# Two heads per step in the attention loops of a two-block transformer kernel, and three edits at stage entries

## The chip, the cores and the metric

The kernel runs on one core of a Trainium2 chip (trn2). The metric is device time in microseconds (us) of one execution, lower is better. Engines are called by the profile's short names: PE is TensorE (PEld its weight loads), DVE is VectorE, ACT is ScalarE, POOL is GpSimd, SP is SyncE. SP issues the DMAs that bring weights into a ring of four 2 MB slots.

## The reference, cut to what matters

Two blocks of two layers each are computed in float32. The first has 256 tokens `x` and 256 context tokens, windowed attention with 8 heads of 64 and a sink, a mixer, and a mixture of 32 experts. The second has two attentions of 8 heads of 64 (windowed with a sink, and forgetting attention), a state-space mixer and a cross attention of 4 heads of 256 to a memory.

```python
# first block, one attention (window_attention; the context tokens alike)
s = concat([q @ k_window.T, q @ k_ctx.T]) * 64 ** -0.5      # masked
p = softmax(concat([sink, s]))[..., 1:]
o = p @ concat([v_window, v_ctx])
# then x = layer_norm(ALPHA * x + g1 * (o @ w_out)); y = hier_moe(x * (1 + sc2) + sh2, ...)
# second block: sliding_window_attention and forgetting_attention have the same shape
o = softmax(q @ k.T * 64 ** -0.5 + mask_or_decay) @ v
```

## The kernel before, in words

Five engine programs are written out by hand and meet only through semaphores. Every engine works its own list in order.

**Attention.** A unit is one head of one tile of 128 queries. The first block has 32 units in layer 0 (tiles of `x`: 512 keys, tiles of the context: 256 keys) and 16 in layer 1 (512 keys). The second block has, in each of its two layers, 16 units of window attention and 16 of forgetting attention, with 128 keys for the first query tile and 256 for the second. For each unit

- PE multiplies queries with keys into one of two score banks (`gqa_score`, L538; `fox_score`, L1053). The operands are 64 rows high; even heads lie in partitions 0 to 63 and odd heads in 64 to 127.
- DVE adds the mask, takes the maximum and tells ACT (`nm_ready`), then does "extra" work of the layer.
- ACT takes the exponential (L1454) into `sbuf_p` and tells PE (`p_ready`).
- PE turns the weights (transposes, `turn`, L493), ACT copies the turned weights out of PSUM (`copy_turned`, L1441), and PE multiplies them with the values (L529).

PE's list has, for unit i: `turn` of i, the score of i+2, `fill(i)`, then a wait for the copy, then the weighted sum of i. A fill is a piece of other work of the layer: half or whole projections (L664, L968, L982), or 64 small matmuls with modulation weights from the ring (`ada`, L554).

ACT's list is not part of the change; it is this loop, in this order:

```python
for i, (n, h) in enumerate(units):          # ScalarE, L1450
    act.wait_ge(nm_ready, T["nm"])
    A(sbuf_p[:, i % 2, 0:nk], ..., ACT.Exp, ...).then_inc(p_ready, 1)
    ...
    if serve: serve(i)                       # Gelu, Sqrt or decay exponentials
    copy_turned(sbuf_pT[:, i % 2, 0:nkc(n), :], nkc(n))   # waits for PE's turn of i
```

**The ring.** A slot is filled again when its tile has been used. In the first block's attention the tile `cx` is used up in fill 16 (layer 0) or fill 9 (layer 1); SP's queue waits for it before it issues the `ada` tiles of fills 19 to 31 or 11 to 13.

**Experts.** After routing PE turns the first block of 128 tokens (`turn_block(0)`, L801). ACT and DVE copy it to `xs_lo` and `xs_hi`, ACT reads the expert's offset and copies its tokens to `xgT` (`expert_tokens`, L1567 and L1568), and PE starts expert 0 (L835). DVE meanwhile makes the output table in seven parts.

**Entry of the second block.** DVE ends the last normalisation row tile by row tile (`combine`, `affine`). PE makes the memory values (L948) and turns row tile 0 of the stream (L493). ACT's list has: the square root of row tile 0 and of row tile 1 (`root_of_row`), each after a copy of memory values, then the last copy and its DMA, then the weighting of row tile 0 (`weighted`, L1640). PE's first projection (L968, 280 columns) needs the latter.

**Entry of the kernel.** SP issues four `ada` tiles, the constants, `x`, `ctx`, then the tile of the key and value projection. PE waits for both `x` and `ctx` before it turns the first row tile.

Of the kernel before, what the change touches and what calls it, by code (L numbers as in the profile page):

```python
# [23 lines left out]
P = 128  # L24
D = 1024
DC = D // P
DEPTH = 2
# [82 lines left out]
def program(nc, d, ctx):  # L110
# [229 lines left out]
    c_in, x_in = sem("c_in"), sem("x_in")  # L340
# [109 lines left out]
    def _(pe):  # L450
# [57 lines left out]
        def attention(units, score, values, nkc, hw, fill=None):  # L508

            per = 512 // hw  # L510
            for i in range(min(2, len(units))):
                score(*units[i])
            bank = None
            for i, (n, h) in enumerate(units):
                if fill and i == 0:
                    fill(0)
                need("p", p_ready)
                turn([sbuf_p[:, i % 2, k * P:(k + 1) * P] for k in range(nkc(n))])
                turned = T["tp"]
                if i + 2 < len(units):  # L520
                    score(*units[i + 2])
                if fill and i > 0:
                    fill(i)
                pe.wait_ge(tp_free, turned)
                if h % per == 0:
                    bank = av_bank()
                o = (h % per) * hw
                for k in range(nkc(n)):
                    last = mm(bank[:, o:o + hw], sbuf_pT[:, i % 2, k, :], values(n, h, k),  # L529
                              start=(k == 0), stop=(k == nkc(n) - 1))  # L530
                if h % per == per - 1:
                    last.then_inc(av_full, 1)

# [8 lines left out]
        for l in range(DEPTH):  # L542
# [21 lines left out]
            if l == 0:  # L564
                pe.wait_ge(c_ready, 1)
                for j in range(4):
                    ada(g + j)
                pe.wait_ge(const_in, 16)
                turn_mod_columns()
                g += 4  # L570
                pe.wait_ge(x_in, 32)
# [35 lines left out]
            if l == 0:  # L607
                turn_stream(0)
                for t in range(4):
                    if t + 1 < 4:  # L610
                        turn_stream(t + 1)
                        pe.wait_ge(tp_free, T["tp"] - 2)
                    else:
                        pe.wait_ge(tp_free, T["tp"])
                    keys_values(t)
                release(kv_at)
                for t in range(nt):
                    queries(t)
                    if t == 0:
                        pe.wait_ge(mem_norm, 1)  # L620
                        nc.tensor.transpose(tp_bank()[:, 0:80], nmem_rows,
                                            ident[0:80, 0:80]).then_inc(tp_full, 1)
                    else:
                        turn_memory(t - 1)
                release(q_at)
                for t in range(nt):
                    gates_in(t)
                    if t == 0:
                        turn_memory(3)
                    else:  # L630
                        turn_qk(t - 1)
            else:
                turn_stream(0)
                pe.wait_ge(tp_free, T["tp"])
                keys_values(0)
                queries(0)
                turn_stream(1)
                gates_in(0)
                pe.wait_ge(tp_free, T["tp"])
                keys_values(1)  # L640
                queries(1)
                release(q_at)
                turn_stream(2)
                gates_in(1)
                turn_stream(3)
                pe.wait_ge(tp_free, T["tp"] - 2)
                keys_values(2)
                pe.wait_ge(tp_free, T["tp"])
                keys_values(3)
                release(kv_at)  # L650
# [195 lines left out]
            def expert(u, i, peeled):  # L846
# [13 lines left out]
                pe.wait_ge(m_xc, i * UNROLL + (B0 + l + u + 1))  # L860

# [97 lines left out]
        for l in range(DEPTH):  # L959
# [214 lines left out]
            def turn_attended(t):  # L1174

                need("h", h_ready)
                for c in (0, 4):
# [6 lines left out]
                      lambda i: turn_attended(0) if i == 6 else None)  # L1184
# [13 lines left out]
    def _(sp_):  # L1198
# [14 lines left out]
        for l in range(DEPTH):  # L1213
# [4 lines left out]
            if l == 0:  # L1218
# [3 lines left out]
                sp_.dma_start(S[:, 2:4, :], d["ctx"].rearrange("(t p) n -> p t n", p=P)).then_inc(x_in, 16)  # L1222
# [209 lines left out]
    def _(act):  # L1432
# [32 lines left out]

        def root_of_row(t):
# [3 lines left out]
        for l in range(DEPTH):  # L1470
# [104 lines left out]

            take_block(0)
            blocks_taken(1)
            act.wait_ge(plan_ready, l + 1)
            expert_tokens(0, slice(0, 1), m_xc)
# [39 lines left out]
            root_of_row(1)  # L1619
            values_out(3)  # L1620
            act.wait_ge(sc_free, T["sc"])
            act.dma_start(kv_d[l][:, 2048:4096], values).then_inc(kv_out, 16)

# [11 lines left out]
        def weighted(out, c, t, k, l):  # L1635

            T["tp"] += 1
            act.wait_ge(tp_full, T["tp"])
            for i in range(4):
                last = A(hT16[:, out + c + i, t * P:(t + 1) * P], tpb(T["tp"] - 1)[:, i * P:(i + 1) * P], ACT.Copy,  # L1640
                         scale=wcol[:, k, l, c + i:c + i + 1])
            last.then_inc(tp_free, 1)

        def weighted_stream(t, k, n, l):

            for c in (0, 4):
                weighted(0, c, t, k, l)
# [26 lines left out]
        for l in range(DEPTH):  # L1674
            for t in range(NX):
                weighted_stream(t, 0, 0, l)
            for t in range(NX):
# [3 lines left out]
                      lambda i: sums_to_memory(l) if i == 12 else None)  # L1681
# [31 lines left out]
    def _(dve):  # L1713
# [202 lines left out]
        for l in range(DEPTH):  # L1916
# [462 lines left out]
            done()  # L2379

# [17 lines left out]

            take_block(0)
# [369 lines left out]
```

## Time and profile before

| | us |
|---|---|
| median of 3 runs | 2381.55 |
| fastest and slowest of them | 2375.36, 2384.82 |
| the profiled execution: device time | 2384.37 |
| the profiled execution: span from first to last instruction | 2382.6 |

The profile gives times from the span's start. The views used are a timeline (instructions in order of time, neighbours of one kind merged), a table of busy times by stretch (group 1 shows layer 0's attention, layer 0's experts and a forgetting attention), the chain of work that ended last, and the list of DMA issues. In a timeline a float32 matmul is two instructions, so "x2" is one 64-row score; the ends of matmuls are modelled, their starts are recorded.

### The profile page before, as it was taken

Reading aid. Unit: us, or ns where it says so; the run is one execution under the profiler, and the core shown is the slowest. Engines: PE = TensorE matmul, PEld = TensorE weight load, DVE = VectorE, ACT = ScalarE, POOL = GpSimd, SP = SyncE. Lnnn points to the kernel's source line nnn. Section 1 sums busy time; section 2 is a strip of 40 time slices with the busy share of each in tenths; the row PEclk is TensorE's granted clock in tenths of the full one; section 3 lists DMA queues with packets and bytes.
Section 4 is the critical chain, followed back from the end, with each engine's and each line's share of the span. In section 5 each row is a group of like instructions: output and inputs, shape, how many; then the busy total and the mean of one; then the engine's idle time right before and its main releaser. Section 6 shows DMA issues by size and latency. Waiting matters only on the chain.

```text
span 2382.6 us, 30155 instructions
## 1 busy us (share of the span) xinstructions
PE 2118.2 (89%) x11971; PEld 1248.2 (52%) x11972; DVE 786.5 (33%) x1832; ACT 468.5 (20%) x1061; POOL 189.9 (8%) x240
## 2 busy tenths in 40 slices
PE   6999998789887888998877878788999999999998
PEld 4556565444443334756433434344775575775574
DVE  1354574111111106546211111114456412456513
ACT  2132202111111111421211111111123112112212
POOL 1000002101111110000111111111000000000000
PEclk7999999899999999999999999998999999999999
DMA  9234649999999994476999999995343333342230
GB/s 363 106 124 183 287 150 353 423 387 396 395 427 427 425 391 155 186 301 225 415 424 425 424 425 424 426 386 233 142 160 112 108 148 130 142 160 107 106 138 22
DMA packets 62728, 640.95 MB, mean 269 GB/s; under 512 B 15852, under 2 KB 16276, under 8 KB 24096
## 3 DMA queue, kind: packets, MB, share of 16 engines
q1 hardware_dynamic: 41584, 588.39, 60.1%
q0 software_dynamic: 19984, 44.74, 5.3%
q10 hardware_dynamic: 1056, 6.37, 0.7%
q8 instruction: 73, 1.20, 0.2%
q14 instruction: 31, 0.25, 0.0%
HBM read 622.50 MB, written 44.17 MB: 280 GB/s over the span
## 4 chain that ended last, share of the span: by engine, by line
PE 71%; DMA 20%; DVE 5%; ACT 3%; issue 2%; SPq 0%; ACTq 0%; POOL 0%; POOLq 0%; DVEq 0%
PE ps L835 18%; DMA ring<-in_moe 16%; PE ps L968 10%; PE ps L505 9%; PE ps L982 6%; PE ps L1081 5%; PE ps L493 3%; PE ps L664 3%; PE ps L529 2%; PE ps L1153 2%; PE ps L841 2%; PE ps L538 2%; DVE scr L1739 2%; PE ps L740 2%; DMA ring<-in_denseA 2%
## 5 line engine op out<-in xcount | busy, mean ns | idle before, releaser
L835 PE MATMUL ps<-ring,scr 128*64 128x256 f32 (+1 forms) x4800 | 699.5, 448 | 108.4 <-DMA ring<-in_moe 55.1
L835 PEld LDWEIGHTS ps<-ring,scr 128*64 128x64 f32 x4800 | 350.5, 142 | 436.4 <-issue 183.6
L968 PE MATMUL ps<-ring,hT 128*128 128x512 f32 (+1 forms) x576 | 246.2, 579 | 6.6 <-ACT hT L1640 6.6
L1739 DVE TENSOR_TENSOR scr<-ps,scr 128x512 f32<-128x512 f32 (+3 forms) x98 | 54.7, 558 | 507.2 <-PE ps L835 415.0
L505 PE MATMUL ps<-ring,hT 128*128 128x512 f32 (+1 forms) x512 | 203.2, 556 | 8.3 <-ACT hT L1484 7.7
L2397 DVE COPY scr<-ps 128x1024 f32<-128x1024 f32 x64 | 78.4, 1225 | 378.2 <-PE ps L835 343.1
L1369 POOL DMA_INDIRECT ys_scratch<-scr,ytab x128 | 125.1, 977 | 844.0 <-DVE scr L2397 809.9
L968 PEld LDWEIGHTS ps<-ring,hT 128*128 128x128 f32 x576 | 107.7, 192 | 121.9 <-issue 111.6
L1441 ACT ACTIVATE scr<-ps 128x256 f32<-128x256 f32 (+2 forms) x168 | 71.3, 436 | 455.6 <-PE ps L493 455.5
L505 PEld LDWEIGHTS ps<-ring,hT 128*128 128x128 f32 x512 | 98.6, 196 | 103.1 <-issue 91.0
L982 PE MATMUL ps<-hT,ring 128*128 128x256 f32 x640 | 150.6, 390 | 0.0
L982 PEld LDWEIGHTS ps<-hT,ring 128*128 128x128 f32 x640 | 120.6, 193 | 20.4 <-issue 2.4
L1594 ACT ACTIVATE scr<-ps 128x512 f32<-128x512 f32 x56 | 33.5, 597 | 492.5 <-PE ps L835 443.9
L529 PEld LDWEIGHTS ps<-scr 128*128 128x128 f32 x512 | 72.2, 192 | 32.3 <-issue 23.6
L1573 ACT ACTIVATE scr<-ps 128x512 f32<-128x512 f32 x64 | 38.2, 597 | 247.6 <-PE ps L891 221.0
L1454 ACT ACTIVATE scr<-scr,small 128x256 f32<-128x256 f32 (+2 forms) x128 | 67.6, 528 | 46.1 <-DVE small L1743 36.7
L529 PE MATMUL ps<-scr 128*128 128x64 f32 x512 | 73.1, 271 | 3.8 <-ACT scr L1441 3.2
L554 PE MATMUL ps<-ring,small 128*32 128x128 f32 x1536 | 54.4, 302 | 23.2 <-DMA ring<-in_denseA 23.2
L891 PE MATMUL ps<-cst,scr 64*128 64x64 f32 x240 | 20.5, 247 | 60.1 <-DVE scr L1739 60.1
L493 PE MATMUL ps<-cst,scr 128*128 128x128 f32 x332 | 60.9, 280 | 8.7 <-ACT scr L1454 6.5
L664 PE MATMUL ps<-hT,ring 128*128 128x512 f32 (+1 forms) x192 | 66.7, 495 | 0.0
L554 PEld LDWEIGHTS ps<-ring,small 128*32 128x32 f32 x1536 | 46.6, 121 | 36.4 <-issue 18.6
(328 smaller groups left out, 2108.1 us busy)
## 6 DMA issues: line engine op xcount, KB each, us to landing
ring<-in_moe SPq DMA_DIRECT2D x192, 2048.0 KB, 15.2
ring<-in_denseB SPq DMA_DIRECT2D x48, 2048.0 KB, 7.7
ring<-in_denseA SPq DMA_DIRECT2D x36, 2048.0 KB, 15.4
scr<-ys_scratch POOLq DMA_DIRECT2D x6, 1024.0 KB, 6.2
modB<-mod_scratch POOLq DMA_DIRECT2D x10, 512.0 KB, 12.1
ring<-kv_scratch SPq DMA_DIRECT2D x2, 2048.0 KB, 8.2
tok_scratch<-hb POOLq DMA_DIRECT2D x6, 512.0 KB, 2.9
memT_scratch<-modB ACTq DMA_DIRECT2D x2, 1024.0 KB, 6.7
```

What stands on the lines that cost most here:

```text
L493: last = nc.tensor.transpose(bank[:, i * P:(i + 1) * P], c, ident)
L505: last = mm(bank[:, 0:cols], lhs(c), w(c), start=(c == 0), stop=(c == n - 1))
L529: last = mm(bank[:, o:o + hw], sbuf_pT[:, i % 2, k, :], values(n, h, k), start=(k == 0), stop=(k == nkc(n) - 1))
L554: last = mm(bank[32 * q:32 * q + 32, 0:P], cact32[:, c, :], w[:, c, q * P:(q + 1) * P], start=(c == 0), stop=(c == DC - 1))
L664: last = mm(T["open"][:, 0:tok], w[:, c, off:off + P], hT8[:, c, 0:tok], start=(c == 0), stop=(c == DC - 1))
L835: last = mm(out, lhs(c)[:, 0:64], w(c)[:, half * q:half * (q + 1)], start=(c == 0), stop=(c == n - 1))
L968: last = mm(T["open"][:, 0:cols], hT16[:, c, t * P:(t + 1) * P], w[:, c, 0:cols], start=(c == 0), stop=(c == DC - 1))
L982: last = mm(T["open"][:, q * 256:(q + 1) * 256], w[:, c, m * P:(m + 1) * P], hT16[:, c, :], start=(c == 0), stop=(c == DC - 1))
L1081: last = mm(bank, lhs(c), w[:, c, :], start=(c == 0), stop=(c == DC - 1))
L1369: pool.indirect_dma_start(halves, bass.IndirectOffsetOnAxis(ap=ytab[:, h, b:b + 1], axis=0), y[:, h * 512:(h + 1) * 512], None, bounds_che ...
L1739: return V.tensor_tensor(out, a, b, op)
L2397: V.tensor_copy(ysb[:, p, :].rearrange("p (n x) -> p n x", n=2), ps[:, 6:8, :]).then_inc(m_ye, 1)
```

## The change

PE's attention loop takes two units at a time: both turns, both next scores next to each other, both fills, both weighted sums. The cross attention keeps one unit at a time (`step=1`). ACT's copy of the summed decays moves from unit 12 to 13, as PE now makes them after the turn of 13. The three edits at entries: PE waits for `x` alone and for `ctx` before row tile 2; the first expert's tokens go from PSUM straight to `xgT`, half by ACT (after a new semaphore `cols_clear` from DVE) and half by DVE (`cols_dve`); and at the second block's entry ACT weights row tile 0 before it takes the square root of row tile 1.

```diff
+            def turn_weights(i):
                 need("p", p_ready)
-                turn([sbuf_p[:, i % 2, k * P:(k + 1) * P] for k in range(nkc(n))])
-                turned = T["tp"]
-                if i + 2 < len(units):
-                    score(*units[i + 2])
-                if fill and i > 0:
-                    fill(i)
-                pe.wait_ge(tp_free, turned)
+                turn([sbuf_p[:, i % 2, k * P:(k + 1) * P] for k in range(nkc(units[i][0]))])
...
+            if fill:
+                fill(0)
+            for i in range(0, len(units), step):
+                group = range(i, i + step)
+                for k in group:
+                    turn_weights(k)
+                turned = T["tp"]
+                for k in group:
+                    if k + 2 < len(units):
+                        score(*units[k + 2])
+                for k in group:
+                    if fill and k > 0:
+                        fill(k)
+                for k in group:
+                    pe.wait_ge(tp_free, turned - (i + step - 1 - k))
+                    weigh(k)
...
-                pe.wait_ge(x_in, 32)
+                pe.wait_ge(x_in, 16)
...
+                        if t + 1 == 2:
+                            pe.wait_ge(ctx_in, 16)
...
                 pe.wait_ge(m_xc, i * UNROLL + (B0 + l + u + 1))
+                if peeled and u == 0:
+                    pe.wait_ge(cols_dve, l + 1)
...
+            act.wait_ge(cols_clear, l + 1)
+            act.wait_ge(rows_T, 2 * K0 + 1)
+            A(xgT[:, 0, 0:4, :], ps[:, block_banks(0)[0], :].rearrange("p (c x) -> p c x", c=4),
+              ACT.Copy).then_inc(m_xc, 1)
             take_block(0)
-            blocks_taken(1)
             act.wait_ge(plan_ready, l + 1)
-            expert_tokens(0, slice(0, 1), m_xc)
...
             root_of_row(0)
             values_out(2)
-            root_of_row(1)
+            if l < DEPTH - 1:
+                root_of_row(1)
             values_out(3)
             act.wait_ge(sc_free, T["sc"])
             act.dma_start(kv_d[l][:, 2048:4096], values).then_inc(kv_out, 16)
+            if l == DEPTH - 1:
+                for c in (0, 4):
+                    weighted(0, c, 0, 0, 0)
+                root_of_row(1)
...
-                      lambda i: sums_to_memory(l) if i == 12 else None)
+                      lambda i: sums_to_memory(l) if i == 13 else None)
...
+            tell(V.tensor_copy(mx[:, 1:2], mx[:, 0:1]), cols_clear)
...
+            dve.wait_ge(rows_T, 2 * K0 + 2)
+            V.tensor_copy(xgT[:, 0, 4:8, :],
+                          ps[:, block_banks(0)[1], :].rearrange("p (c x) -> p c x", c=4)).then_inc(cols_dve, 1)
             take_block(0)
```

## Rows read from the trace of the kernel before

**Rows 1.** Busy by stretch: us, PE, PEld, DVE, ACT, POOL; PEclk, DMA share, GB/s.

```profile
117.00:207.00 90.00, 89.26 (x645) 52.03 (x644) 42.07 (x106) 31.43 (x61) 2.31 (x4) 1.00 0.20 83
470.00:890.00 420.00, 354.30 (x2123) 173.07 (x2120) 51.06 (x53) 61.73 (x105) 52.71 (x55) 0.95 0.98 409
1761.00:1837.00 76.00, 74.59 (x276) 46.58 (x277) 51.18 (x150) 18.47 (x59) 0.00 (x0) 0.98 0.30 111
```

**Rows 2.** Timeline of PE, first block's attention, layer 0: start us, us, instruction.

```profile
118.37 1.13 PE L538 MATMUL ps<-scr 64*128 64x512 f32 x4 [0.74 <-ACT scr L1441]
119.43 3.70 PE L664 MATMUL ps<-hT,ring 128*128 128x512 f32 x8
122.97 0.60 PE L493 MATMUL ps<-cst,scr 128*128 128x128 f32 x4
123.50 1.12 PE L538 MATMUL ps<-scr 64*128 64x512 f32 x2
124.55 0.66 PE L529 MATMUL ps<-scr 128*128 128x64 f32 x4
```

**Rows 3.** Timeline of ACT in the same stretch.

```profile
123.61 0.60 ACT L1441 ACTIVATE scr<-ps 128x512 f32<-128x512 f32 x1 [1.27 <-PE ps L493]
124.71 0.19 ACT L1454 ACTIVATION_READ_ACCUMULATOR scr<-scr,small 128x1 f32 x1
...
132.72 1.28 ACT L1454 ACT_TABLE_LOAD   x1
```

**Rows 4.** Timelines of PE and ACT, window attention of the second block: 128 keys.

```profile
1699.19 0.28 PE L493 MATMUL ps<-cst,scr 128*128 128x128 f32 x1
1699.40 0.48 PE L538 MATMUL ps<-scr 64*128 64x128 f32 x2
1699.81 0.92 PE L982 MATMUL ps<-hT,ring 128*128 128x256 f32 x3
...
1699.97 0.19 ACT L1454 ACTIVATION_READ_ACCUMULATOR scr<-scr,small 128x1 f32 x1
```

**Rows 5.** The same with 256 keys.

```profile
1721.36 0.39 PE L493 MATMUL ps<-cst,scr 128*128 128x128 f32 x2
1721.68 0.70 PE L538 MATMUL ps<-scr 64*128 64x256 f32 x2
1722.30 0.40 PE L1024 MATMUL ps<-small,cst 128*128 128x16 f32 x2
...
1722.46 0.19 ACT L1454 ACTIVATION_READ_ACCUMULATOR scr<-scr,small 128x1 f32 x1
```

**Rows 6.** Chain that ended last, after `cx` is used, layers 0 and 1.

```profile
211.05 7.54 DMA ring<-in_denseA
...
1017.67 8.56 DMA ring<-in_denseA
```

**Rows 7.** Timeline at the entry of layer 0's experts.

```profile
369.41 0.69 DVE L2384 COPY scr<-ps 128x512 f32<-128x512 f32 x1 [0.79 <-PE ps L801]
...
372.64 0.69 PE L835 MATMUL ps<-ring,scr 128*64 128x256 f32 x2 [3.33 <-ACT scr L1568]
```

**Rows 8.** Stretches at expert entries, layers 0 and 1: us, PE, PEclk, DMA, GB/s.

```profile
374.00:384.00 10.00, 10.00 (x76) 0.79 0.86 312
1126.00:1134.00 8.00, 8.00 (x60) 0.80 0.69 236
```

**Rows 9.** Timelines of PE and ACT at the second block's entry.

```profile
1643.31 1.04 PE L493 MATMUL ps<-cst,S 128*128 128x128 f32 x8
...
1648.69 2.18 ACT L1640 ACTIVATE hT<-ps,small 128x128 f32<-128x128 f32 x8 [0.42 <-ACT hb L1530]
...
1650.92 5.98 PE L968 MATMUL ps<-ring,hT 128*128 128x280 f32 x16 [6.58 <-ACT hT L1640]
```

**Rows 10.** DMA issues from 13.0 to 14.0 us: count, size, us to landing; PE's projection.

```profile
ring<-in_denseA SPq DMA_DIRECT2D x1, 2048.0 KB, 26.3
...
39.54 1.19 PE L505 MATMUL ps<-ring,hT 128*128 128x512 f32 x1 [0.95 <-ACT hT L1484]
```

More of the change, by code:

```diff
@@ L339, in program @@
     par_in = sem("par_in")
-    c_in, x_in = sem("c_in"), sem("x_in")
+    c_in, x_in, ctx_in = sem("c_in"), sem("x_in"), sem("ctx_in")
+    cols_clear, cols_dve = sem("cols_clear"), sem("cols_dve")
     bias_first, bias_rest = sem("bias_first"), sem("bias_rest")
@@ L506, in rows_times, with attention @@
             last.then_inc(acc_full, 1)
-        def attention(units, score, values, nkc, hw, fill=None):
+        def attention(units, score, values, nkc, hw, fill=None, step=2):
             per = 512 // hw
@@ L512, in attention, with weigh @@
                 score(*units[i])
[L513 to L516, printed above, removed]
+            T["bank"] = None
+            def turn_weights(i):
                 need("p", p_ready)
-                turn([sbuf_p[:, i % 2, k * P:(k + 1) * P] for k in range(nkc(n))])
-                turned = T["tp"]
-                if i + 2 < len(units):
-                    score(*units[i + 2])
-                if fill and i > 0:
-                    fill(i)
-                pe.wait_ge(tp_free, turned)
+                turn([sbuf_p[:, i % 2, k * P:(k + 1) * P] for k in range(nkc(units[i][0]))])
+            def weigh(i):
+                n, h = units[i]
                 if h % per == 0:
-                    bank = av_bank()
+                    T["bank"] = av_bank()
                 o = (h % per) * hw
                 for k in range(nkc(n)):
-                    last = mm(bank[:, o:o + hw], sbuf_pT[:, i % 2, k, :], values(n, h, k),
+                    last = mm(T["bank"][:, o:o + hw], sbuf_pT[:, i % 2, k, :], values(n, h, k),
                               start=(k == 0), stop=(k == nkc(n) - 1))
@@ L1183, in _ @@
                       lambda n, h, k: vm[:, k, h * 256:(h + 1) * 256], lambda n: 2, 256,
-                      lambda i: turn_attended(0) if i == 6 else None)
+                      lambda i: turn_attended(0) if i == 6 else None, step=1)
             released[g + 2] = (av_full, T["av"])
@@ L1221, in _ @@
                 sp_.dma_start(S[:, 0:2, :], d["x"].rearrange("(t p) n -> p t n", p=P)).then_inc(x_in, 16)
-                sp_.dma_start(S[:, 2:4, :], d["ctx"].rearrange("(t p) n -> p t n", p=P)).then_inc(x_in, 16)
+                sp_.dma_start(S[:, 2:4, :], d["ctx"].rearrange("(t p) n -> p t n", p=P)).then_inc(ctx_in, 16)
                 dense(lambda i: tiles[4 + i], 2, baseA[l] + 4)
@@ L1464, in attention, with weighted @@
                 for_dve(lambda: A(esk, esk, ACT.Exp))
+        def weighted(out, c, t, k, l):
+            T["tp"] += 1
+            act.wait_ge(tp_full, T["tp"])
+            for i in range(4):
+                last = A(hT16[:, out + c + i, t * P:(t + 1) * P], tpb(T["tp"] - 1)[:, i * P:(i + 1) * P], ACT.Copy,
+                         scale=wcol[:, k, l, c + i:c + i + 1])
+            last.then_inc(tp_free, 1)
         def root_of_row(t):
@@ L1633, in root @@
             for_dve(lambda: A(nrm[:, k, t:t + 1], nrm[:, k, t:t + 1], ACT.Sqrt))
[L1635 to L1642, printed above, removed]
         def weighted_stream(t, k, n, l):
-            for c in (0, 4):
+            for c in (0, 4) if (k, l, t) != (0, 0, 0) else ():
                 weighted(0, c, t, k, l)
```

## The prediction

> **What bounds the kernel now.** I read the busy times by stretch first. In layer 0's attention PE is busy 89.26 of 90 us at the full clock while the DMAs are at 0.20; in a forgetting attention it is 74.59 of 76; beside the experts the DMAs are at 0.98 and PE waits for weights [rows 1]. So attention is PE's, and the experts are the DMAs'. The chain of waits gives the exception: after `cx` is used up, the chain waits 7.54 and 8.56 us for the next tile [rows 6], and the tiles of the later fills stand in the same queue. What PE does after `cx` in layer 0 is therefore hidden up to the last tile, what it does before `cx` moves everything behind it. The timelines then show a unit piece by piece. The attention's stretches are followed by PE's projections or by the experts' weight stream, which starts when PE releases slots, so a shift at the end of an attention is a shift of the whole.
>
> **Scores side by side: the gain.** The trace holds one such pair already, at each attention's start: two 512-key scores (x4) start at 118.37 and the next matmul at 119.43, 1.06 us; a lone score starts at 123.50 and the next matmul at 124.55, 1.05 us [rows 2]. A pair costs what one score costs. Lone ones cost 0.41 us with 128 keys [rows 4] and 0.62 with 256 [rows 5], both from start to next start, the change of tile height included. Each pair saves one of these: about 1.03, 0.41 and 0.62.
>
> The Trainium skill (TensorE: Matmul & The Clock Gate, Part 3) has a measured table in which four 32-row tiles gain 3.07 times rather than four. As an estimate from that page, a pair would cost 1.3 singles, and the sum below would grow by some 12 us. The rows of this kernel show the pair at the price of one, and I go by them.
>
> **The two turns: the cost.** Now the second turn of a pair stands right behind the first on PE and waits for the second exponential. ACT's list has the copy of the first head's turned weights ahead of that exponential, and the copy waits for the first turn. Before, a score and a fill stood between the turns and hid this. So every pair has a new chain: turn, copy, exponential, turn. Its length is in the rows. With 512 keys: turn at 122.97, copy at 123.61, the next head's exponential done (its accumulator read) at 124.71 + 0.19 = 124.90 [rows 2, 3]. With 0.05 for the semaphore, an estimate, the second turn can start 1.98 after the first, where the turn alone takes 0.53 (122.97 to 123.50). The hole is 1.45 us. With 128 keys: 1699.19 to 1700.16 + 0.05, less the turn's 0.21, is 0.81 [rows 4]. With 256: 1721.36 to 1722.65 + 0.05, less 0.32, is 1.02 [rows 5]. Queued behind the waiting turn on PE are both scores, both fills and both weighted sums; DVE waits for the scores. In each shape the hole is 0.40 us more than the saving.
>
> **Sum over the attentions.** *Layer 0 of the first block, up to fill 16.* Seven pairs at 1.45 - 1.03 = 0.42 are 2.9; the pair (14, 15) has 256-key scores to pair, 1.45 - 0.62 = 0.8; at fill 16 the pair (16, 17) has paid its hole of 1.0 and turn 17 (0.3 [rows 5]), the scores 18 and 19 costing what 18 cost. That is 5.1. ACT also loads its table anew (1.28) before the exponential that follows Gelu in unit 2 and Sqrt in unit 6 [rows 3]; both are the second exponential of a pair, so 2.6 us that were hidden are in the hole. Behind `cx` only one extra weighted sum is left, 0.3. Layer 0: +8.0.
>
> *Layer 1.* Five pairs up to fill 9 are 2.1, Sqrt in unit 2 is 1.3, and weighted sum 8 now comes after fill 9 (0.8 less, an estimate: four of its eight passes take up to 0.66 [rows 2]): +2.5. Behind that, the tile wait of 8.56 hides the work up to fill 11; then two holes of 1.45 with one saving of 1.03, a weighted sum more: +2.0. Layer 1: +4.5.
>
> *Second block, each of four attentions.* Three pairs of 128 keys at +0.4 (the first is nearer 0.3, since its second turn had to wait already), the fourth has 256-key scores to pair, 0.81 - 0.62 = 0.2; three pairs of 256 at 0.4; the last has no scores, 1.0. That is 3.5, and 14.0 for four. Attentions together: +26.5. The bounds: with the holes as long but no table load exposed and layer 1's tail hidden, 22; with another 0.1 us of semaphores for each of 56 pairs, 32.
>
> **Experts' entry.** PE starts 372.64 [rows 7]. Afterwards it needs ACT's copy from the first bank and DVE's from the second, which at 369.41 + 0.69 ends at 370.10: 2.5 us earlier. PE's earlier start is worth only what the DMAs lost in waiting for its slot. They moved 312 GB/s for 10 us where the stage has 409: 2.4 us lost; in layer 1 236 for 8 us: 3.4 us [rows 1, 8]. I take 2.0 and 3.0, as some restart delay stays; bounds 0 and 5.8 in all. The table's parts on DVE move back by one copy (0.69 [rows 7]) and are hidden by expert 0's matmuls; without that cover they cost as much.
>
> **Second block's entry.** The square root of row tile 1 kept the weighting of row tile 0 until 1648.69, though its turn began at 1643.31 and lasted 1.04 [rows 9]. The last copy of memory values and its DMA issue now stand ahead of it, for which I allow 1.0 us from the end of PE's memory matmuls (a copy of 512 columns is 0.60 [rows 3], a DMA issue and semaphores are the rest, an estimate), so it starts at 1644.4, ends 2.2 later, and PE projects at 1646.6 instead of 1650.92: 4.3 us. That projection's 16 passes took 5.98 us; at the rate of L664 (3.70 for 8 passes of 512 columns [rows 2], so 0.25 for 280) they take 4.0. If the shorter pause of 2.3 us doesn't slow PE, 2.0 more. I take 6.5, bounds 4.3 and 6.5. The square root is asked for by DVE only later, so ACT isn't late for it.
>
> **Kernel's entry.** Nothing. The key and value tile is issued between 13 and 14 us and lands 26.3 later, at about 39.4, and PE projects at 39.54 [rows 10]: PE waits for that tile with or without `ctx`. If it didn't, one DMA of 1 MB, 2.5 us at 409 GB/s [rows 1], would be the gain. The moved copy of decay sums stands behind a turn whose next follower on PE is two fills away; nothing.
>
> **The sum.** 26.5 - 5.0 - 6.5 - 0 = +15.0 us. The profiled execution took 2384.37, 2.8 over the median of 2381.55, and would take 2399; on the median I say 2397. With the bounds (22 - 5.8 - 6.5 - 2.5 = +7 and 32 - 0 - 4.3 = +28) the forecast's own range is 2389 to 2410. Runs spread from 2375 to 2385, so half a per cent (12 us) is about what can be told from no change; 2393.5 is its upper edge.
>
> **Rivals.**
>
> *The hole is covered.* If ACT had the second exponential done when the first head is turned, the pairs would only save: up to `cx` 7.8 in layer 0, some 6 in layer 1, 3.7 in each of four attentions, 29, and with the entries 40: 2341, faster. For it: DVE delivers both maxima well before, 42.07 us busy of 90 [rows 1]. Against: the list of ACT, and the copy ahead of the exponential in every unit [rows 3]. It decides if the exponential starts before the copy. 0.07.
>
> *Holes and entries nearly cancel.* Table loads fall outside the holes, layer 1's tail is hidden, the entries bring their full bound: +5 to +11, 2387 to 2392, within half a per cent. All terms are small against the runs' spread, so this is not remote. 0.25.
>
> *DVE becomes the bound.* With two scores at once DVE gets its work in one lump and idles while PE turns. In forgetting attention it is busy 51.18 of 76 us [rows 1], 6.4 us a pair of some 9.5, but more in the second query tile. If there it filled the pair, PE's serial piece (1.34 to the second turn, 0.32, 0.62: 2.3 us) would come on top in 4 pairs of 2 layers: 18 more, 2415. 0.05. The Trainium skill (TensorEngine Tiling (Array Packing), PSUM Bottleneck) warns of just this, that packing speeds the array but not the emptying of PSUM. By it the holes would move from ACT to DVE; the busy times leave a third of DVE free.
>
> *The pair doesn't run side by side in mid-loop*, where a turn precedes it: the savings (7.8, 5, 15) go, 2425. Against: [rows 2]. 0.03.
>
> My forecast, 0.60. Faster by over 0.5%: 0.08; within: 0.27 (the second rival and a little of the forecast); slower: 0.65. The range that leaves out no more than 2 in 10 reaches into the second rival: 2388 to 2412.
>
> **What would show it.** In the profile after: scores in mid-loop as one x4 group of about 1.1 us; PE idle before every second turn of a pair, released by ACT L1454, about 1.45, 1.0 and 0.8 us by shape, 56 times, and 2.7 in units 3 and 7 of layer 0; fills at the same length; the tile wait after `cx` as long as before; expert 0 starting about 0.9 us after the last transpose; the second block's first projection 2.3 us after its turn. The forecast is wrong if the idle time before the second turn is small, if that idle time brings PE's clock down in the fills (1.00 and 0.98 now [rows 1]), or if DVE ends the waits instead of ACT.

## The result, and the profile after

The changed kernel takes 2410.34 us (median of 4 runs, 2404.55 to 2416.17) against 2380.88 (median of 4, 2375.36 to 2384.82): 1.0128 times the time before, 95% interval 1.0107 to 1.0149, or +29.5 us. It is slower, as forecast, and inside the range of 2388 to 2412, but by twice the +15 of the sum. The profiled executions differ by 31.8 us (2416.17 and 2384.37). One run of one experiment below (the table loads moved) took 3256.34 us where the other three took 2403 to 2406, and is left out of its median.

The page of each kernel has one row for the turns of attention weights. After the bar stand the busy time, the mean of one in ns, and the idle time before them with what ended it. First before, then after:

```profile
L493 PE MATMUL ps<-cst,scr 128*128 128x128 f32 x332 | 60.9, 280 | 8.7 <-ACT scr L1454 6.5
```

```profile
L494 PE MATMUL ps<-cst,scr 128*128 128x128 f32 x332 | 64.3, 291 | 73.9 <-ACT scr L1474 71.7
```

PE waits 65.2 us more ahead of its turns, and what ends nearly all of it is ScalarE's exponential (L1474). The prediction's holes (1.45, 1.02 and 0.81 us in 56 pairs, with three table loads) add up to 64.5. That the two agree so well is partly chance. In PE's timeline the holes without a table load are 1.39, 0.96 or 0.75 us, 0.06 less than forecast, but for four that are longer: 1.59 and 1.81 us in layer 0, and 2.21 us in the first pair of each forgetting attention. In those, ScalarE's exponential itself had waited for VectorE. PE's timeline of the changed kernel in layer 0 shows them and what stands behind them (start, length, instructions; in brackets the idle time before and what ended it):

```profile
125.19 0.66 PE L494 MATMUL ps<-cst,scr 128*128 128x128 f32 x4 [1.39 <-ACT scr L1474]
125.77 1.13 PE L554 MATMUL ps<-scr 64*128 64x512 f32 x4
...
135.58 0.66 PE L494 MATMUL ps<-cst,scr 128*128 128x128 f32 x4 [2.87 <-ACT scr L1474]
136.17 1.44 PE L554 MATMUL ps<-scr 64*128 64x512 f32 x4
137.53 3.26 PE L570 MATMUL ps<-ring,small 128*32 128x128 f32 x64
```

The first hole is 1.39 us (1.45 in the prediction, from [rows 2, 3]). The one with the table load behind Gelu is 2.87 (2.73). Behind that one the two scores take 1.44 instead of 1.13, and a pass of 64 matmuls 3.26. The chain of waits of the changed kernel shows the order inside a pair (start, length, piece), and then the release of the tile behind `cx`:

```profile
146.16 0.46 PE ps L494 x4
146.64 0.60 ACT scr L1461
147.24 0.71 ACT scr L1474 x2
...
147.99 0.65 PE ps L494 x4
148.64 1.06 PE ps L554 x4
...
158.24 1.28 ACT L1474
159.54 0.82 ACT scr L1474 x2
...
160.40 0.83 PE ps L494 x4
161.24 2.01 PE ps L554 x4
...
224.50 7.68 DMA ring<-in_denseA
```

Turn, copy (L1461), exponential (L1474), turn: the chain that the prediction drew from [rows 2, 3]. At 148.64 the pair of scores costs 1.06 us, as one did; at 161.24, behind the table load of the square root, it costs 2.01. The tile wait behind `cx` is 7.68 us at 224.50; in [rows 6] it was 7.54 at 211.05. The windows of the same stretches give PE's clock (columns: the stretch, its length, busy time of PE, its weight loads, VectorE, ScalarE and GpSimd, granted clock, DMA share, GB/s):

```profile
136.00:140.00 4.00, 4.00 (x55) 2.59 (x56) 1.75 (x4) 1.02 (x2) 0.00 (x0) 0.61 0.02 4
...
158.00:162.00 4.00, 1.60 (x6) 0.94 (x8) 0.00 (x0) 2.92 (x5) 1.17 (x2) 0.84 1.02 438
...
172.00:180.00 8.00, 6.61 (x83) 4.07 (x83) 3.96 (x11) 2.57 (x6) 0.00 (x0) 0.79 0.06 20
180.00:225.00 45.00, 39.88 (x291) 24.16 (x290) 15.85 (x40) 10.11 (x27) 0.00 (x0) 1.00 0.00 1
```

Before, this attention ran at 1.00 [rows 1]. Now the granted clock is 0.61, 0.84 and 0.79 in three stretches behind holes; 0.61 over four us is near 0.5, the lower of its two levels (1.2 of 2.4 GHz). From 180 us on it is 1.00 again, though each pair still has its hole there (1.39 us at 196, 0.96 at 219).

In the second block the holes are there and the clock is not touched (1.00 and 0.98 in windows of 80 us; the 0.98 comes from a dip at the start of each forgetting attention, 0.91 over 20 us, which the kernel before has as well). A pair with 128 keys, in the chain, answers to [rows 4]:

```profile
1712.08 0.13 PE ps L494
...
1712.23 0.28 ACT scr L1461
1712.51 0.39 ACT scr L1474 x2
...
1712.94 0.33 PE ps L494
1713.27 0.42 PE ps L554 x4
```

The second turn starts 0.73 us after the first has ended; 0.81 was forecast. The pair of scores takes 0.42.

The entries. At the experts of layer 0 PE now waits for VectorE's copy alone (compare [rows 7]):

```profile
386.94 0.69 DVE L2428 COPY scr<-ps 128x512 f32<-128x512 f32 x1 [0.60 <-PE ps L819]
...
388.20 6.05 PE L853 MATMUL ps<-ring,scr 128*64 128x256 f32 x54 [1.36 <-DVE scr L2428]
```

It waits 1.36 us behind its last turn where it waited 3.33 (about 0.9 was forecast). In ten us at the start of the experts the DMAs move 395 GB/s (312 before), in layer 1 377 over 8 us (236) [rows 8]. At the second block's entry (compare [rows 9]):

```profile
1663.77 1.04 PE L494 MATMUL ps<-cst,S 128*128 128x128 f32 x8
...
1664.99 2.18 ACT L1491 ACTIVATE hT<-ps,small 128x128 f32<-128x128 f32 x8 [0.42 <-PE ps L494]
...
1667.22 4.04 PE L988 MATMUL ps<-ring,hT 128*128 128x280 f32 x16 [2.41 <-ACT hT L1491]
...
1673.53 1.09 PE L494 MATMUL ps<-cst,S 128*128 128x128 f32 x8 [2.27 <-DVE S L1766]
```

The projection starts 2.41 us after the turn and takes 4.04, as forecast (2.3 and 4.0), but then PE waits 2.27 us for row tile 1, which VectorE has only now. At the kernel's entry PE's first turn of the stream starts at 31.23 instead of 33.30, but its wait ahead of the first projection grows from 0.95 to 2.57 us: the projection starts at 39.10 instead of 39.54 [rows 10], about when its tile lands (issued between 13 and 14 us, 26.0 us to landing), and the first scores at 118.60 instead of 118.37 [rows 2].

Read off the two chains at the same pieces of work, 31.5 of the 31.8 us come from these stretches:

| Stretch | Forecast | Chains |
|---|---|---|
| Layer 0 attention up to the tile wait | +7.7 | +13.2 |
| Layer 0, behind it up to the next projections | +0.3 | +4.1 |
| Layer 0 from there to layer 1's first projection (experts) | -2.0 | -3.3 |
| Layer 1 attention up to its tile wait | +2.5 | +5.2 |
| Layer 1, behind it | +2.0 | +5.1 |
| Experts of layer 1 | -3.0 | -2.7 |
| Second block's entry | -6.5 | -5.1 |
| Second block's four attentions | +14.0 | +15.0 |

### The profile page after: what moved, and what is told of

Read it like the earlier page. It is cut to its first block, busy times and chain, and to the rows that moved or that the text cites. A ratio compares the mean times of both kernels' runs of the same rounds, so it can differ in the third digit from the quotient of the medians.

```text
span 2414.3 us, 30152 instructions
## 1 busy us (share of the span) xinstructions
PE 2093.7 (87%) x11971; PEld 1237.6 (51%) x11972; DVE 787.3 (33%) x1836; ACT 472.4 (20%) x1059; POOL 189.9 (8%) x240
## 4 chain that ended last, share of the span: by engine, by line
PE 68%; DMA 20%; DVE 5%; ACT 5%; issue 2%; SPq 0%; POOL 0%; POOLq 0%; DVEq 0%; ACTq 0%
PE ps L853 17%; DMA ring<-in_moe 16%; PE ps L988 10%; PE ps L506 9%; PE ps L1002 6%; PE ps L1101 5%; PE ps L494 3%; PE ps L682 3%; PE ps L528 3%; PE ps L1173 2%; PE ps L859 2%; PE ps L758 2%; DVE scr L1766 2%; PE ps L570 1%; ACT scr L1474 1%
## 5 line engine op out<-in xcount | busy, mean ns | idle before, releaser
L506 PE MATMUL ps<-ring,hT 128*128 128x512 f32 (+1 forms) x512 | 204.4, 558 | 10.7 <-ACT hT L1513 10.2
L1461 ACT ACTIVATE scr<-ps 128x256 f32<-128x256 f32 (+2 forms) x168 | 71.3, 436 | 370.6 <-PE ps L494 370.5
L494 PE MATMUL ps<-cst,scr 128*128 128x128 f32 x332 | 64.3, 291 | 73.9 <-ACT scr L1474 71.7
L1474 ACT ACTIVATE scr<-scr,small 128x256 f32<-128x256 f32 (+2 forms) x128 | 67.9, 530 | 143.3 <-DVE small L1771 72.5
L494 PEld LDWEIGHTS ps<-cst,scr 128*128 128x128 f32 x332 | 40.0, 151 | 94.9 <-ACT scr L1474 88.9
L528 PEld LDWEIGHTS ps<-scr 128*128 128x128 f32 x512 | 67.2, 197 | 13.8 <-issue 12.6
L1766 DVE TENSOR_TENSOR scr<-ps,cst 128x256 f32<-128x256 f32 (+2 forms) x96 | 32.8, 341 | 108.6 <-PE ps L554 85.4
```

The costliest lines, as they stand in the source:

```text
L494: last = nc.tensor.transpose(bank[:, i * P:(i + 1) * P], c, ident)
L506: last = mm(bank[:, 0:cols], lhs(c), w(c), start=(c == 0), stop=(c == n - 1))
L528: last = mm(T["bank"][:, o:o + hw], sbuf_pT[:, i % 2, k, :], values(n, h, k), start=(k == 0), stop=(k == nkc(n) - 1))
L1474: A(sbuf_p[:, i % 2, 0:nk], sbuf_s[:, i % 2, 0:nk], ACT.Exp, bias=nm[:, n, h:h + 1], accum_out=rsum[:, n, h:h + 1]).then_inc(p_ready, 1)
L1766: return V.tensor_tensor(out, a, b, op)
```

## The experiments

All are held against the time of the kernel before in the same comparison, whose median lay between 2378.5 and 2380.9.

**ScalarE takes both exponentials first.** One edit, in ScalarE's list alone; the memory attention, which is not paired, keeps its order:

```
-  for i: exp(i); serve(i); copy_turned(i); after(i)
+  for each pair: exp(i); exp(i+1); copy_turned(i); copy_turned(i+1)
+                 serve(i); serve(i+1); after(i); after(i+1)
```

> ScalarE's list in the three paired attentions of each block takes both exponentials of a pair first, then both copies of turned weights; all else as in the changed kernel. Theory (the hole is ScalarE's copy standing ahead of the second exponential; it costs 1.45, 1.02 and 0.81 us a pair, brings PE's clock down in the first block, and hides the saving of one score a pair): PE's idle time before the turns falls from 73.9 us to under 15, the scores (x4) still take about 1.1 us, and the pairs now save what was worked out, 29 us in all; with the three entries at -11 (measured in the changed kernel's chain: -3.3, -2.7, -5.1) the time is about 2345, between 2338 and 2358. Rival A (the pair itself is late: VectorE has not delivered the second maximum, so the second exponential cannot start earlier): idle time before turns stays above 45 us, named by VectorE, time above 2390. Rival B (the extra time lies in the slower clock and the tails whatever the holes do): PE's granted clock from 158 to 180 us stays under 0.9 and the time stays above 2375.

Measured: 2341.58 us, 0.9849 times before (0.9829 to 0.9868). Run again later: 2344.41, 0.9846 (0.9830 to 0.9863). The page's row of turns, then a row of the windows, and PE's groups of scores by shape with half the time of before, 18.1 us where a lone order has 31 to 34:

```profile
L494 PE MATMUL ps<-cst,scr 128*128 128x128 f32 x332 | 54.8, 280 | 21.7 <-ACT scr L1477 19.5
...
158.00:180.00 22.00, 22.00 (x224) 14.90 (x223) 10.91 (x28) 6.34 (x15) 1.14 (x2) 1.00 0.30 126
...
L554 PE MATMUL ps<-scr 64*128 64x512 f32 x64 | 18.1, 641 | 1.2 <-ACT scr L1461 1.2
```

So 68.8 us, by the medians, come from the order of one engine's list. The edit moves more than the copy: `serve` (Gelu, the square root, the decays), with the table loads that it brings, also goes behind both exponentials. The next but one experiment leaves ScalarE's list alone, and the one with the table loads moved puts these at a few us. The clock is at 1.00 from 158 to 180 us once PE no longer pauses there. Idle time before the turns was to fall under 15 and is 21.7: a smaller wait is left, which the experiments with VectorE's work below take up.

**The entries alone.** Attention by one head at a time (`step=1`, and the sums' copy back at unit 12), the rest as changed.

> Attention by one head at a time as before the change (turn, score, fill, weighted sum), with the three edits at stage entries kept. Theory: the entries are worth what the chain of the changed kernel showed, 3.3 + 2.7 at the experts and 5.1 at the second block, nothing at the kernel's entry: -11, so about 2370 (2365 to 2375). By the prediction's terms it would be -11.5. Rival (the gain at the entries was only time given back that the pairs had lost, as the weights of the next stage had been loaded meanwhile): -4 or less, 2377 to 2381.

Measured: 2368.41 us, 0.9963 (0.9946 to 0.9980), 10.9 less than before; idle time before the turns is 8.7 again. The entries keep their gain. The pairs without holes are worth 26.8 us more (2341.58), the pairs with holes cost 41.9.

**A fill between the two turns.** PE's order changes, ScalarE's list stays as changed:

```
-  turn(i); turn(i+1); score(i+2); score(i+3); fill(i); fill(i+1)
+  turn(i); fill(i); turn(i+1); score(i+2); score(i+3); fill(i+1)
```

> PE's order in a pair becomes turn, fill, turn, two scores, fill, two weighted sums; ScalarE's list is that of the changed kernel (copy ahead of the second exponential). Theory: the first fill (1.9 to 3.6 us in the first block) hides copy and second exponential, so the hole goes from every pair that has a fill, and stays where there is none (unit pair 18 of layer 0 and pairs after unit 14 of layer 1, one of 1.0 to 1.45 us each) and, for about half, at the Gelu pair: 2345 to 2362. Rival A (VectorE is the one that is late, as the scores of the next pair now start later by one fill): PE's idle time before the first turn of a pair rises to over 1 us each, time above 2375. Rival B (the hole is not the cause): no change from the changed kernel, 2405 to 2415.

Measured: 2341.89 us, 0.9845 (0.9825 to 0.9864), a little below the 2345 to 2362 expected. The page's row of turns:

```profile
L494 PE MATMUL ps<-cst,scr 128*128 128x128 f32 x332 | 62.4, 285 | 25.9 <-ACT scr L1475 23.6
```

Idle before the turns is 25.9 us (73.9 in the changed kernel). Copy and exponential are as long as before, but PE now has work beside them. Two unlike edits, one in ScalarE's list and one in PE's, that have the hole in common give the same time.

**Pairs in the second block only.** `step=1` in the first block's two attentions.

> The changed kernel with the first block's two attentions back at one head at a time; the second block's four attentions stay in pairs, the entries as changed. Theory: the first block's pairs cost 27.6 us and the second block's 15.0 by the chains, independent of each other, so this loses the 27.6: about 2383 (2377 to 2389), level with the kernel before. Rival (the first block's loss is mostly given back behind it, or the second block's is a shift that comes from the first): above 2395 or below 2374.

Measured: 2385.51 us, 1.0025 (1.0014 to 1.0037). By these medians the first block's pairs cost 24.8 us and the second block's 17.1 (2385.51 - 2368.41); by the chains 27.6 and 15.0.

**PE kept busy in the hole.** In units with 512 keys PE turns the first head's weights again into the bank of the second turn:

```
   bank = tp_bank()
+  for j in range(kept):        # 8, or 16 behind a table load
+      transpose(bank[j % 4], sbuf_p[0][j % 4])
   need("p", p_ready)
   transpose(bank, sbuf_p[i % 2])
```

> The changed kernel, and PE fills the hole ahead of the second turn of each pair with 512 keys (first block) with transposes of the first head's weights into the bank that the second turn then overwrites: 8 of them (0.88 us), 16 in units 3 and 7 of layer 0 and 3 of layer 1. The holes stay, PE only isn't idle in them. Theory (PE's pauses bring its clock down): the granted clock from 158 to 180 us goes from 0.8 to 0.9 up to 1.00, and the pieces that ran long come back to their length (scores 2.01 to 1.06, the pass after the Gelu pair 3.19 to 1.89, and so on: 4.8 us up to the release of cx in layer 0, 2.1 in layer 1), 7 us in all: about 2403, between 2399 and 2407. Rival (the clock falls for another reason): granted clock and time as in the changed kernel, 2408 or more.

Measured: 2405.87 us, 1.0106 (1.0087 to 1.0125), 4.5 less than the changed kernel, with intervals that overlap; 2.5 less than expected. The chains say more: its projections behind layer 1's attention start at 1063.94, in the changed kernel at 1074.66. Of these 10.7 us, 9.5 lie in the two attentions and the rest in stretches without pairs; part of them is not seen at the end, where the profiled executions differ by 7.0. Two rows of its windows, and then of its chain the stretch where the clock fell after all:

```profile
158.00:162.00 4.00, 3.58 (x13) 1.70 (x14) 1.67 (x4) 0.96 (x3) 0.00 (x0) 1.00 0.99 424
172.00:180.00 8.00, 8.00 (x96) 5.48 (x93) 4.63 (x11) 0.87 (x3) 0.00 (x0) 1.00 0.01 3
...
214.69 0.54 PE ps L526 x2
215.23 1.15 PE ps L562 x4
```

With work in the holes the clock stays at 1.00 in the stretches that had 0.84 and 0.79, and the scores and passes have their length. It fell at 214.69 (the pair of 256-key scores takes 1.15 us instead of 0.63), behind a hole of 1.05 us that this kernel doesn't fill (256 keys).

**Table loads out of the hole.** `i == 2` and `i == 6` become 3 and 7 in layer 0, the square root's 2 becomes 3 in layer 1.

> The changed kernel; ScalarE does Gelu of layer 0 in unit 3 instead of 2, the square root in unit 7 instead of 6, and in layer 1 in unit 3 instead of 2, so that each follows the second exponential of a pair instead of standing ahead of it. Theory: the two table loads and Gelu (4.5 us in pair (2, 3)) and one table load in each of two other pairs (1.3 each) leave the holes, 7 us; if those long holes are also what brought PE's clock down behind them, up to 5 more: 2398 to 2404. Rival (a hole of 1.45 us alone is enough to bring the clock down, and VectorE then waits for Gelu instead): -3 or less, 2407 to 2411.

Measured: 2404.61 us (median of three), 1.0104 (1.0080 to 1.0128), 5.7 less than the changed kernel where 7 to 12 were expected, with intervals that overlap. Up to the tile wait it does what was said: the wait begins at 216.35 instead of 224.50, and layer 0's clock stays at 1.00 up to 180 us, though the holes of 1.4 us are still there. In layer 1 it does not. PE's timeline:

```profile
986.00 0.79 PE L494 MATMUL ps<-cst,scr 128*128 128x128 f32 x4 [1.39 <-ACT scr L1474]
986.72 2.08 PE L554 MATMUL ps<-scr 64*128 64x512 f32 x4
988.73 2.44 PE L570 MATMUL ps<-ring,small 128*32 128x128 f32 x64
```

Behind a hole of 1.39 us the scores take 2.08. So the length of the one hole doesn't decide whether the clock falls; what does is left open.

**Scores apart.** Exponentials first, but turn, turn, score, fill, score, fill:

```
   for k in group:
       score(k + 2)
-  for k in group:
       fill(k)
```

> Exponentials first, as in the first experiment (2341.6), but the two scores of a pair stand apart on PE: turn, turn, score, fill, score, fill, two weighted sums. Theory: what that kernel gains over single heads is the one score a pair that runs beside the other; apart they cost 1.03, 0.62 and 0.41 us a pair again, 25 to 29 us: 2366 to 2371, level with the entries alone. Rival (the order by pairs is itself what gains, because PE's waits for turned weights go): 2342 to 2352.

Measured: 2372.68 us, 0.9976 (0.9960 to 0.9993), 31.1 above the first experiment (25 to 29 were expected) and, within the noise, level with the entries alone. Its group of 512-key scores:

```profile
L553 PE MATMUL ps<-scr 64*128 64x512 f32 x64 | 31.4, 641 | 1.2 <-ACT scr L1460 1.2
```

31.4 us against 18.1 for the same 64 instructions. What the pairs gain is thus the score that runs beside another: one a pair at 1.03, 0.62 and 0.41 us is 34 us in all, and the two comparisons give 26.8 and 31.1.

**Gelu ahead of the copies.** As the first experiment, with `serve` right behind the two exponentials.

> Exponentials first, as in the first experiment (2341.6), and what ScalarE does for VectorE beside them (Gelu, square root, the decays) right behind the two exponentials, ahead of the two copies. Theory: there PE stood 5.0 us (145.7 to 150.7) because VectorE waited for Gelu ahead of unit 4's scores; Gelu now starts about 2 us earlier, while the copies have over 5 us until the weighted sum: 3 to 5 us less, 2336 to 2339. Rival (the copies come late instead, or VectorE is late for other reasons): 2340 to 2345.

Measured: 2346.86 us, 0.9862 (0.9842 to 0.9882); the first experiment had 2341.58 and 2344.41. That is above both ranges and no gain, and the reading behind it was wrong. The chain of the first experiment's kernel had been read as waiting for Gelu:

```profile
142.04 3.65 PE ps L682 x8
...
145.78 0.70 DVE scr L2063
...
149.83 0.82 ACT scr L1477 x2
...
150.70 0.66 PE ps L494 x4
```

VectorE starts (L2063) when PE's product ends: it waits for the product, not for Gelu. That product is a fill of the same pair, and VectorE takes it ahead of the odd head's score. Nor did PE stand for 5.0 us, as this expectation and the next have it: it works through its other fill and the weighted sums and is idle for 0.77 us ahead of the turn at 150.70. The 5.00 us are ScalarE's wait for the maximum.

**VectorE's other work behind the pair.** As the first experiment, and in VectorE's loop:

```
   maximum(i)
-  extra(i)
   maximum(i + 1)
+  extra(i)
   extra(i + 1)
```

> Exponentials first, as in the first experiment (2341.6), and VectorE does what it does beside the attention (products and rows taken from PSUM, convolution, decays) after both heads' maxima of a pair instead of after each. Reason: there VectorE stood ahead of the odd head's score waiting for a product that PE makes only behind the pair's turns (145.3 to 145.8, then 3.9 us until the second exponential; PE idle 5.0 us), and in the forgetting attention the same work sat between the two heads. Theory: PE's idle time before the turns (21.7 us) falls below 8, the time by 8 to 15 us: 2327 to 2334. Rival (VectorE is simply full there, so the work only moves): idle as before, 2339 to 2346.

Measured: 2331.80 us, 0.9793 (0.9775 to 0.9810). In the same comparison the first experiment's kernel, run again, took 2344.41:

> The first experiment's kernel again, beside the one above on one chip: 2341.6, between 2338 and 2346.

The page's row of turns, and a window over a forgetting attention:

```profile
L494 PE MATMUL ps<-cst,scr 128*128 128x128 f32 x332 | 52.2, 279 | 11.2 <-ACT scr L1477 9.0
...
1720.00:1796.00 76.00, 75.07 (x319) 50.08 (x319) 51.90 (x152) 19.66 (x62) 0.00 (x0) 1.00 0.41 160
```

Idle time before the turns falls from 21.7 to 11.2 us, not below 8 as expected. VectorE is busy 51.90 of 76 us there and PE 75.07. It was the order of VectorE's work that held PE up, not its amount. This is the fastest version of the study, 48.7 us below the kernel before.

**Each entry by itself.** Attention by one head at a time, with only the experts' entry and then only the second block's; both keep the moved load of `ctx`. Against the kernel with all entries, the first undoes

```
-            if l < DEPTH - 1:
-                root_of_row(1)
+            root_of_row(1)
             values_out(3)
...
-            if l == DEPTH - 1:
-                for c in (0, 4):
-                    weighted(0, c, 0, 0, 0)
-                root_of_row(1)
```

and the second (on ScalarE; VectorE's copy of the other half and the wait for it go too)

```
-            A(xgT[:, 0, 0:4, :], ps[:, block_banks(0)[0], :], ACT.Copy).then_inc(m_xc, 1)
             take_block(0)
+            blocks_taken(1)
             act.wait_ge(plan_ready, l + 1)
+            expert_tokens(0, slice(0, 1), m_xc)
```

> Attention by one head at a time; of the entries only the experts' (the first block's two halves copied by ScalarE and VectorE side by side) and the moved load of ctx are kept. Theory: PE starts 2.0 us earlier behind the last transpose in each layer (3.33 us idle before, 1.36 in the changed kernel), and the expert stage, which the DMAs set, is that much shorter: -4 to -6 against the kernel before, some 2374. Rival (the DMAs had nothing to gain, as other slots were free): -1 to 0.

> Attention by one head at a time; of the entries only the second block's (row tile 0 weighted ahead of row tile 1's square root) and the moved load of ctx are kept. Theory: the chain of the changed kernel showed 5.1 us there, what is left of 6.5 because PE now waits for VectorE's row tile 1: -5 against the kernel before, some 2374, and by the chain the long projection of 48 passes starts 5 us earlier behind the last output copy of the experts. Rival (with single heads VectorE or the transfers take the whole of it back): -1 to 0.

Measured: 2375.47 us (0.9975, 0.9962 to 0.9989) and 2374.61 us (0.9980, 0.9967 to 0.9993), 4.8 and 5.7 below the 2380.31 of before. Their sum is 10.5, and together they gave 10.9, so within the noise they add up. In the second of them the projection of row tile 0 takes 5.73 us (5.98 before), behind the same pause of 2.41 us behind which it took 4.04 in the changed kernel. So the 2.0 us that a shorter pass was to bring come either not at all or are waited for, as in the changed kernel, and a shorter pause alone does not bring them.

## Why the prediction was right, and why its size was not

**The chain in a pair** was right: its place, its order, its releaser and its length (1.39 of 1.45, 0.73 of 0.81). The sum of the holes (65.2 of 64.5 us) was right as well, with the chance told above. The exponentials in front and the fill between show that this is the cause. The price of a pair of scores was right too (1.06 us in mid-loop). The rival "the pair doesn't run side by side" is out by the scores apart.

**"In each shape the hole is 0.40 us more than the saving"** held for the holes and scores, but with 512 keys PE's clock was left out. This is the mis-sized term: the first block's attentions were put at +12.5 and came to +27.6. Up to the tile wait of layer 0 the parts can be taken apart, each counted from the kernel's own first scores. With the table loads moved it is +5.5 (5.1 forecast for the pairs). The table loads are another 2.9, by the kernel kept busy against that one, read at 160 us, ahead of the dip at 214.69 (2.6 forecast). The rest of the 13.2, 4.8 us, is the clock; the pieces that ran long there add up to the same 4.8 (scores 2.01 for 1.06, a pass 3.19 for 1.89, and so on). In layer 1 the clock took 2.6 us up to the tile wait (+5.2 there, +2.6 with PE kept busy), and 3.2 behind it, where two groups took 3.31 and 3.43 us instead of 1.73 and 1.80. By these pieces the slow clock took some 12 us of the 27.6 (4.8, 2.6 and 3.2 here, and 1.6 in layer 0's tail, below). The prediction named a falling clock as what would make it wrong, and gave it no price and no chance. Its upper bound, +28, was made of longer semaphores and entries that bring little; neither came. So that +29.5 still lies inside the range is luck. (Its lower bound is also off: with all three table loads and the tail taken out, 26.5 leaves 20.6, not 22.)

That the clock falls because of the holes is shown by the kernel that fills them with work and by the two that remove them: from 158 to 180 us the clock is 1.00 in all three, 0.84 in the changed kernel. How much of the time it is can be said less well: 4.5 us by the medians with only the 512-key holes filled, up to 9.5 by the chains of that kernel's two attentions.

**"Behind `cx` only one extra weighted sum is left, 0.3"** was wrong, since the transfers on the chain were taken for waits of PE. In the kernel before, once the first tile has come, PE waits in this tail 0.66 us for VectorE, 0.47 for ScalarE and 1.56 for a tile, and that was all the cover there was:

```profile
236.30 0.63 PE L529 MATMUL ps<-scr 128*128 128x64 f32 x4 [0.66 <-DVE hb L1739]
...
251.37 0.66 PE L529 MATMUL ps<-scr 128*128 128x64 f32 x4 [0.47 <-ACT scr L1441]
...
253.86 1.95 PE L554 MATMUL ps<-ring,small 128*32 128x128 f32 x64 [1.56 <-DMA ring<-in_denseA]
```

These three rows of PE's timeline in the changed kernel end the tail:

```profile
262.93 0.44 PE L494 MATMUL ps<-cst,scr 128*128 128x128 f32 x2 [0.96 <-ACT scr L1474]
...
268.96 0.44 PE L494 MATMUL ps<-cst,scr 128*128 128x128 f32 x2 [1.81 <-ACT scr L1474]
269.32 3.07 PE L570 MATMUL ps<-ring,small 128*32 128x128 f32 x64
```

The three waits, 2.7 us, are gone. What is added is 1.0 up to the first turn behind the tile (half of it the extra weighted sum that was forecast), 0.4 to 0.6 in each of five pairs, together 2.6 (each loses 0.96 and saves 0.63, and the second turn takes longer behind a pause), the last hole of 1.81 with nothing saved, and 1.6 of slow clock in the last two groups. That is 7.0 - 2.7 = 4.3, against 4.1 on the chains.

**Layer 1 behind its tile wait** came to +5.1 where +2.0 was forecast, and by another way than the one drawn. The wait of 8.56 us for the tile of fill 11 is no longer on the chain; the transfer for fill 13 is, and the last two groups of the attention stand behind it at the slow clock:

```profile
1038.08 17.80 DMA ring<-in_denseA
...
1062.57 3.31 PE ps L693 x16
1065.87 3.43 PE ps L528 x16
```

Up to fill 13 PE's new holes cost nothing. Behind it come one hole with nothing saved (1.39 us, where the kernel before waits 0.69 for ScalarE), one more weighted sum (0.9), the 3.2 us of slow clock in the two groups and some 0.7 in the turns around them.

**The second block** (+15.0 of +14.0) and the **entries** (-11.1 by the chains, -10.9 measured alone, of -11.5) were right in sum. At the second block 1.4 us of the 6.5 are missing: the prediction looked at row tile 0 alone, and PE now waits 2.27 us for row tile 1. The experts' share of one profiled execution is not good to better than a few us, since that stage varies by as much: layer 1's first expert starts at 1113.71 and at 1119.81 in the two kernels that share all of the code up to there (the entries alone, and the experts' entry by itself). The **kernel's entry** was nothing, as said.

**The rivals.** "The hole is covered" named its condition, the exponential ahead of the copy, and a gain of 40 us, to 2341: built, it took 2341.58, 37.7 below the kernel before in that comparison. "VectorE becomes the bound" was half right: it ended the wait in four pairs of the changed kernel, and once the holes are gone it ends most of them, by the order of its work; when that is changed, half of this idle time goes. The Trainium skill (TensorEngine Tiling (Array Packing), PSUM Bottleneck) warns that packing speeds TensorE and not the emptying of PSUM. The runs agree in part: what held PE up were copies out of PSUM, ScalarE's ahead of an exponential and VectorE's ahead of a score, but through their place in the lists, as both engines had time left. By the estimate from the Trainium skill (TensorE: Matmul & The Clock Gate, Part 3) a pair would have cost 1.3 single scores; at the full clock the runs show one, 1.06 us against 1.05. (The 12 us that the prediction makes of it are nearer 9, three tenths of the savings in its own sum.)

## What to carry to other kernels

When two units are interleaved on one engine, write the other engines' lists in the same groups: an in-order list that still goes unit by unit puts the first unit's last step ahead of the second unit's first, and the gain turns into a hole. Before a stretch is called hidden, add up how long the engine really waits in it, not the length of the transfer on the chain. And a pause on TensorE should be given a second price, that of the matmuls behind it at the slower clock.

## What the runs showed of the hardware

PE's granted clock, 1.00 up to the tile wait of layer 0 before, fell behind pauses of 1.4 to 2.9 us and took a pair of scores from 1.06 to 2.01 us, in the first block alone; in the kernel kept busy it fell once behind 1.05 us. Pauses of like length were harmless elsewhere (1.00 from 180 to 225 us with 1.39 us in a pair). Transposes whose result is thrown away were enough to hold it at 1.00 from 158 to 180 us (0.84 without them). The runs don't tell what separates the two cases.
